# Storing the finished rows of an expert chunk ahead of the gather on GpSimd's queue

## The chip, the cores and the metric

The kernel runs on one core of one Trainium2 chip. The metric is the device time of one execution in microseconds (us). An execution takes in the whole inference step. Before the change the median of 3 runs is 1736.83 us (1732.17 to 1738.75). Profiles show one execution, whose span from the first to the last instruction is given beside its own time.

## The reference

One layer of a streaming encoder over 2176 tokens (2048 of a prompt, 8 streams of 16 new frames) of width 1024, all in 32-bit floats:

```
h = RMSNorm(x);  z = h @ w_in  -> [u_A | v_A | x_B | g_B], 512 columns each
A = u_A * (W_s LN(v_A) + b)                    gating inside 128-frame chunks
B = RG-LRU(causal conv4(x_B)) * gelu(g_B)      a recurrence over time
x = x + concat(A, B) @ w_out
h2 = RMSNorm(x)
x = x + sum over the 2 chosen experts e of  gate_e * (silu(h2 Wg_e) * (h2 Wu_e)) Wd_e
y = RMSNorm(x)
```

A router picks one of 4 groups for a token and then 2 of its 8 experts: 4352 pairs of token and expert over 32 experts. An expert's three matrices are 1024x512, 1024x512 and 512x1024, 2 MB each, 6 MB in all.

## The kernel before

**Two stages.** The first (some 840 us) goes through the tokens in groups of 256: mixer, output product, router. It leaves for every token the row h2 in DRAM (`h2_rows`), the row x in DRAM (`acc_rows`, with a mark behind it that says whether one expert has been added already), and for each expert the list of its tokens with their weights (`slot_table`). The second stage, the expert stage, works through chunks. A chunk is up to 180 slots of one expert; there are sizes 180, 156, 140, 132 and 128, worked off from the largest to the smallest, 32 chunks in this run. The change lies in this stage alone.

**One chunk q, engine by engine.** The engines run loops of their own over q and are held together by semaphores only.

- TensorE (`chunk`, L994): gate and up products of chunk q (L1000, 128 matmuls), then the transposes of the rows gathered for chunk q + 1 (`columns`, L977 to L987, from the tile `xg`, which the profile calls `ri`), which wait until both halves of the gather are in, then the down product (L1012, 64 matmuls), then transposes back into rows (L1021). TensorE runs these in this order; nothing is taken ahead of a waiting instruction.
- ScalarE (`chunk`, L1149): the silu, the squares of the rows finished for chunk q - 1 (L1147), copies out of PSUM.
- VectorE (`chunk`, L1562): the gating product (L1566); after the second of four, `add_rows` (L1550) adds the accumulator rows `part` to the weighted result rows `ysb` of chunk q - 1, half by half, and makes the row numbers for storing: a token that gets its last expert goes to the output, every other row number is moved out of bounds, so that it isn't stored. After the first copy of the down product comes `norm_rows` (L1556, L1559): it waits until the last store of y has landed (`y_stored`), makes `idx_y`, and writes the normalised rows, half 0 into `yfin[0]` (in `gate_sb`) and half 1 into `yfin[1]` (`xcT`).
- SyncE loads the expert matrices for chunk q + 2: gate and up as soon as the gate and up products of q are done, down after the down product.
- GpSimd issues all DMAs with row lists (indirect DMAs). They go to one software queue (q0); the weights go to another (q1). Each indirect DMA comes in two halves of up to 90 rows. Its loop, L760 to L787, does in this order: scatter the sums of chunk q - 1 to `acc_rows` (L766), half by half, each half behind `added`; wait for the gather of the pass before, load the index list for the next gather (`load_index`, L705); `roots` (L731, 1/sqrt of the mean square for the norm); wait for the landing of that scatter; copy the index list into `idx_out`; `fetch_rows` (L725, L727) loads the accumulator rows for chunk q; `row_numbers`; `gather` (L687, L689) loads the h2 rows of chunk q + 2; `load_index` of `idx_nx`; and last `store_rows` (L740, L746), the scatter of the normalised rows to y, both halves behind one wait for both norms.

**Order by carries.** Between two operations that share data on GpSimd stands a small op, `carry` (L372), a 128x1 multiply that waits for a counter and raises it (`carried(n)`, L709 to L712). A loop pass uses 7 of them, so the counts are 7q + 1 to 7q + 7. The same helper is used in the first stage, so the profile's L372 mixes both.

**What is behind the waiting instruction.** GpSimd works through its list in order. What stands behind `store_rows` waits with it.

**The end.** After the loop `roots` and `store_rows` run once more for the rows of the last chunk.

Of the kernel before, what the change touches and what calls it, by code (L numbers as in the profile page):

```python
# [121 lines left out]
def hymba_step(nc, a):  # L122

    with ExitStack() as ctx:  # L124
# [3 lines left out]
        def sem(name):  # L128
            return ctx.enter_context(nc.semaphore(name))
# [84 lines left out]
        n = len(SIZES) * NW  # L214
# [123 lines left out]
        yfin_ready = sem("yfin_ready")  # L338
# [9 lines left out]
        def wait_full(eng, seg, it, job):  # L348
            eng.wait_ge(psum_full[JOBS.bank(seg, job)], JOBS.before(seg, it, job) + 1)
            return ps[JOBS.bank(seg, job)]  # L350
# [17 lines left out]
        def carry(eng):  # L368


            n = next(pads)
            return eng.tensor_tensor(pad[:, n:n + 1], mhalf[:, 0:1], mhalf[:, 0:1], ALU.mult)  # L372
# [214 lines left out]
        def _(pool):  # L587
# [99 lines left out]
            def gather():  # L687
                for h in range(2):
                    pool.indirect_dma_start(xg[:, h, :], None, h2_rows,  # L689
                                            bass.IndirectOffsetOnAxis(ap=idx_in[:, h, 0:1], axis=0),  # L690
                                            bounds_check=NTOK - 1, oob_is_err=False).then_inc(xg_loaded, 16)
# [11 lines left out]
            chunks = pool.value_load(plan[0:1, 2 * P + len(SIZES) - 1:2 * P + len(SIZES)], min_val=2 * len(SIZES), max_val=P - 2)  # L703

            def load_index(q, dst, s):  # L705
                row = pool.value_load(plan[0:1, bass.ds(q + P, 1)], min_val=0, max_val=NE * SLOTS)  # L706
                load_index_at(row, dst, s)

            def carried(n):  # L709

                pool.wait_ge(moe_carry, n)  # L711
                carry(pool).then_inc(moe_carry, 1)  # L712
# [12 lines left out]
            def fetch_rows():  # L725
                for h in range(2):
                    pool.indirect_dma_start(part[:, h, :], None, acc,  # L727
                                            bass.IndirectOffsetOnAxis(ap=idx_out[:, h, 0:1], axis=0),
                                            bounds_check=NTOK - 1, oob_is_err=False).then_inc(part_loaded, 16)

            def roots(n):  # L731

                pool.wait_ge(ysq_ready, 2 * n + 3)
                carried(7 * n + 3)
                nc.gpsimd.tensor_scalar(rstd[0:HF, 0:2], ssq[0:HF, 0:2], 1.0 / D, EPS, ALU.mult,  # L735
                                        ALU.add).then_inc(yms_ready, 1)
                pool.wait_ge(yms_ready, n + 1)
                nc.gpsimd.tensor_tensor(rstd[0:HF, 0:2], rstd[0:HF, 0:2], mhalf[0:HF, 0:2], ALU.pow).then_inc(yrs_ready, 1)  # L738

            def store_rows(n, c):  # L740

                pool.wait_ge(iy_ready, n + 1)
                pool.wait_ge(yfin_ready, 2 * n + 2)
                carried(c)
                for h in range(2):
                    pool.indirect_dma_start(a["y"], bass.IndirectOffsetOnAxis(ap=idx_y[:, h, 0:1], axis=0),  # L746
                                            yfin[h], None,
                                            bounds_check=NTOK - 1, oob_is_err=False).then_inc(y_stored, 16)

            def row_numbers(n):  # L750

                nc.gpsimd.tensor_copy(tok2[:, :, 0:1], idx_out[:, :, 0:1]).then_inc(tok_link, 1)  # L752
                pool.wait_ge(tok_link, n + 1)
                nc.gpsimd.tensor_tensor(tok2[:, :, 1:2], tok2[:, :, 0:1], far[:], ALU.add).then_inc(tok_ready, 1)
# [5 lines left out]
            with pool.Fori(0, chunks) as q:  # L760

                pool.wait_ge(ia_ready, q + 1)
                for h in range(2):
                    pool.wait_ge(added, 2 * q + 1 + h)
                    carried(7 * q + 1 + h)
                    pool.indirect_dma_start(acc, bass.IndirectOffsetOnAxis(ap=idx_a[:, h, 0:1], axis=0),  # L766
                                            ysb[:, h, :], None,
                                            bounds_check=NTOK - 1, oob_is_err=False).then_inc(part_stored, 16)
                pool.wait_ge(xg_loaded, 32 * q + 64)
                load_index(q + 2, idx_in, ix_loaded)  # L770
                roots(q)

                pool.wait_ge(nx_loaded, 16 * q + 16)
                pool.wait_ge(part_stored, 32 * q + 32)
                carried(7 * q + 4)
                nc.gpsimd.tensor_copy(idx_out[:], idx_nx[:]).then_inc(io_ready, 1)  # L776
                pool.wait_ge(io_ready, q + 1)
                carried(7 * q + 5)
                fetch_rows()
                row_numbers(q + 1)  # L780

                pool.wait_ge(ix_loaded, 16 * q + 48)
                wait_full(pool, "chunk", q, "xT3")
                carried(7 * q + 6)
                gather()
                load_index(q + 1, idx_nx, nx_loaded)
                store_rows(q, 7 * q + 7)  # L787
            carried(7 * chunks + 1)
            carried(7 * chunks + 2)
            roots(chunks)  # L790
            store_rows(chunks, 7 * chunks + 4)
            pool.wait_ge(xg_loaded, 32 * chunks + 64)
            pool.wait_ge(nx_loaded, 16 * chunks + 16)
            pool.wait_ge(part_stored, 32 * chunks)
# [837 lines left out]
```

## Time and profile before

| | |
|---|---|
| median of 3 runs | 1736.83 us |
| the profiled execution's own time | 1733.57 us |
| its span | 1732.0 us |
| TensorE matmuls busy | 1653.5 us (95% of the span) |
| TensorE weight loads busy | 1420.2 us (82%), beside the matmuls |
| VectorE busy | 819.7 us (47%) |
| ScalarE busy | 411.8 us (24%) |
| GpSimd busy | 604.7 us (35%) |
| hardware DMA queue q1 (weights, x) | 309.40 MB, 53.9% of the 16 engines' span |
| software DMA queue q0 (row lists) | 54.10 MB, 11.1% |

The busy table is an average over both stages. An engine's time that lies beside another's costs nothing, so a saving or a delay on GpSimd counts only where another engine waits for what GpSimd issues. The views used below are: windows (busy time of each engine, and the DMA engines' share, in a stretch of time), waits (who waited for whom), timeline (instructions in order of time, each with the idle time before it and what ended that), and DMA issues (median time from issue to landing). Waits that the profile calls "issue" have no event that it shows.

### The profile page before, as it was taken

The page shows a single profiled execution, that of the slowest core. Times are in us where ns is not written, and L with a number is a line of the kernel's source. Part 1 is how long each engine was busy: PE and PEld are TensorE (multiplying, and loading weights), DVE is VectorE, ACT ScalarE, POOL GpSimd, SP SyncE. Part 2 cuts the span into 40 slices and gives each one's busy share as a digit, 9 for nine tenths or more (in the row PEclk, how much of TensorE's full clock was granted, in tenths as well). Part 3 has the DMA queues.
Part 4 walks back from the last instruction along what each step waited for, and adds up shares of the span by engine and source line. Part 5 has one row for each costly group of instructions (what it writes and reads, how often), then busy time and mean ns, then how long its engine had stood idle before and what let it go on. Part 6 is the DMA issues. An engine that isn't in the chain of part 4 may idle for free. (4 is left out here: it accounts for less than half of the span.)

```text
span 1732.0 us, 29966 instructions
## 1 busy us (share of the span) xinstructions
PE 1653.5 (95%) x10514; PEld 1420.2 (82%) x10514; DVE 819.7 (47%) x2088; ACT 411.8 (24%) x867; POOL 604.7 (35%) x954
## 2 busy tenths in 40 slices
PE   7889999999999999998599999999999999999993
PEld 5657676776767676766599999999999999999993
DVE  3646665666657565666333333333333334343433
ACT  2313131322314141313022121212212221222121
POOL 1501111110101011111245454545455555555664
PEclk9999999999999999999699999999999999999997
DMA  9580523324241506065678889889999999999961
GB/s 293 195 292 28 167 76 125 117 97 145 71 172 43 200 4 227 1 201 145 217 236 277 258 284 289 288 279 297 290 312 314 312 311 326 325 315 311 319 218 34
DMA packets 169460, 364.11 MB, mean 210 GB/s; under 512 B 39590, under 2 KB 42567, under 8 KB 166088
## 3 DMA queue, kind: packets, MB, share of 16 engines
q1 hardware_dynamic: 136520, 309.40, 53.9%
q0 software_dynamic: 32896, 54.10, 11.1%
q8 instruction: 30, 0.49, 0.1%
q14 instruction: 14, 0.11, 0.0%
HBM read 337.21 MB, written 70.37 MB: 235 GB/s over the span
## 5 line engine op out<-in xcount | busy, mean ns | idle before, releaser
L372 POOL TENSOR_TENSOR pad<-mhalf 128x1 f32<-128x1 f32 x296 | 113.1, 382 | 923.0 <-DVE slot L1461 236.0
L1000 PE MATMUL ps<-w_out_sb,w_in_sb 128*128 128x156 f32 (+4 forms) x3072 | 394.2, 286 | 1.4 <-ACT w_out_sb L1139 1.4
L1000 PEld LDWEIGHTS ps<-w_out_sb,w_in_sb 128*128 128x128 f32 x3072 | 386.0, 190 | 1.6 <-issue 1.6
L821 PE MATMUL ps<-cols_sb,w_in_sb 128*128 128x256 f32 (+1 forms) x1728 | 360.6, 369 | 0.7 <-ACT cols_sb L1055 0.7
L821 PEld LDWEIGHTS ps<-cols_sb,w_in_sb 128*128 128x128 f32 x1728 | 313.6, 191 | 43.9 <-issue 3.8
L1566 DVE TENSOR_TENSOR w_out_sb<-ps,w_out_sb 128x128 f32<-128x128 f32 (+4 forms) x128 | 39.4, 308 | 373.7 <-ACT w_out_sb L1152 373.6
L1152 ACT ACTIVATE w_out_sb<-ps 128x128 f32<-128x128 f32 (+4 forms) x128 | 37.2, 291 | 468.7 <-PE ps L1000 468.7
L900 PE MATMUL ps<-w_out_sb,cols_sb 128*128 128x512 f32 x320 | 140.0, 592 | 1.9 <-issue 1.9
L1000 PE MATMUL ps<-w_out_sb,rows_sb 128*128 128x156 f32 (+4 forms) x1024 | 136.9, 285 | 0.0
L1012 PE MATMUL ps<-w_out_sb,w_in_sb 128*128 128x156 f32 (+4 forms) x1024 | 130.6, 288 | 0.6 <-DVE w_out_sb L1566 0.6
L1000 PEld LDWEIGHTS ps<-w_out_sb,rows_sb 128*128 128x128 f32 x1024 | 130.8, 189 | 0.0
L1012 PE MATMUL ps<-w_out_sb,cols_sb 128*128 128x156 f32 (+4 forms) x1024 | 129.9, 288 | 0.0
L1012 PEld LDWEIGHTS ps<-w_out_sb,w_in_sb 128*128 128x128 f32 x1024 | 127.3, 190 | 0.9 <-issue 0.8
L1012 PEld LDWEIGHTS ps<-w_out_sb,cols_sb 128*128 128x128 f32 x1024 | 127.4, 191 | 0.0
L900 PEld LDWEIGHTS ps<-w_out_sb,cols_sb 128*128 128x128 f32 x320 | 60.2, 190 | 75.0 <-issue 75.0
L845 PE MATMUL ps<-w_in_sb,cols_sb 128*128 128x512 f32 x272 | 119.9, 594 | 0.0
L1572 DVE COPY w_out_sb<-ps 128x256 f32<-128x256 f32 (+4 forms) x128 | 56.5, 453 | 133.2 <-PE ps L1012 133.2
L727 POOL DMA_INDIRECT gate_sb<-acc_rows,idx_out x66 | 87.7, 1329 | 29.4 <-issue 21.9
L845 PEld LDWEIGHTS ps<-w_in_sb,cols_sb 128*128 128x128 f32 x272 | 50.5, 190 | 57.4 <-issue 57.4
L1048 ACT ACTIVATE h2T<-rows_sb 128x1024 f32<-128x1024 f32 x34 | 35.8, 1053 | 217.4 <-DVE rows_sb L1365 186.9
L689 POOL DMA_INDIRECT ri<-h_rows,idx_in x68 | 68.9, 1014 | 41.6 <-issue 35.8
L1159 ACT COPY w_out_sb<-ps 78x512 f32<-78x512 f32 (+4 forms) x64 | 37.2, 581 | 193.1 <-PE ps L1021 193.1
(228 smaller groups left out, 1982.9 us busy)
## 6 DMA issues: line engine op xcount, KB each, us to landing
w_in_sb<-in_w_gate SPq DMA_DIRECT2D x32, 2048.0 KB, 9.2
w_in_sb<-in_w_up SPq DMA_DIRECT2D x16, 2048.0 KB, 20.3
w_in_sb<-in_w_down SPq DMA_DIRECT2D x16, 2048.0 KB, 19.6
rows_sb<-in_w_up SPq DMA_DIRECT2D x16, 2048.0 KB, 21.4
cols_sb<-in_w_down SPq DMA_DIRECT2D x16, 2048.0 KB, 19.6
w_out_sb<-in_w_out SPq DMA_DIRECT2D x31, 1024.0 KB, 6.5
w_out_sb<-w_mixed SPq DMA_DIRECT2D x23, 1024.0 KB, 5.8
rows_sb<-in_x SPq DMA_DIRECT2D x34, 512.0 KB, 4.0
```

The source lines that it names most:

```text
L372: return eng.tensor_tensor(pad[:, n:n + 1], mhalf[:, 0:1], mhalf[:, 0:1], ALU.mult)
L689: pool.indirect_dma_start(xg[:, h, :], None, h2_rows, bass.IndirectOffsetOnAxis(ap=idx_in[:, h, 0:1], axis=0), bounds_check=NTOK - 1, oob_ ...
L727: pool.indirect_dma_start(part[:, h, :], None, acc, bass.IndirectOffsetOnAxis(ap=idx_out[:, h, 0:1], axis=0), bounds_check=NTOK - 1, oob_i ...
L821: mm = pe.matmul(bank[:, cc * n:(cc + 1) * n], w_in_v[:, k, col:col + P], hT[:, k, 0:n], start=(k == 0), stop=(k == KD - 1))
L845: mm = pe.matmul(bank[:, :], hT[:, k, t * P:(t + 1) * P], w_in_v[:, k, DA:2 * DA], start=(k == 0), stop=(k == KD - 1))
L900: mm = pe.matmul(bank[:, :], lhs[:, k, :], w_q[s][:, k, :], start=(k == 0), stop=(k == 3))
L1000: mm = pe.matmul(bank[:, m * CH:m * CH + size], w[:, k, f * P:(f + 1) * P], xTm[:, k, :, 0:size // 2], start=(k == 0), stop=(k == KD - 1))
L1012: mm = pe.matmul(bank[:, k * CH:k * CH + size], wd_e[i][:, f, d:d + P], hTm[:, f, 0:size], start=(f == 0), stop=(f == KE - 1))
L1152: nc.scalar.activation(sg[:, f, 0:size], bank[:, 0:size], ACT.Silu).then_inc(sg_ready, 1)
L1159: nc.scalar.copy(ysb[0:size // 2, 0, i * BANK:(i + 1) * BANK], bank[0:size // 2, :])\
L1566: V.tensor_tensor(hTm[:, f, 0:size], bank[:, CH:CH + size], sg[:, f, 0:size], ALU.mult)\
L1572: V.tensor_copy(yT[:, 2 * j:2 * j + 2, 0:size], pair(bank, size)).then_inc(read("chunk", f"y{j}"), 1)
```

## The change

`store_rows(q)` moves from the end of GpSimd's loop pass to the place directly behind `fetch_rows` and `row_numbers`, ahead of the gather and of the load of `idx_nx`. In `store_rows` the one wait for both norms becomes a wait for each half ahead of its own scatter, and each half gets a carry of its own, as the scatter to `acc_rows` has it. A pass so uses 8 carries, and all counts go from 7q to 8q. The other engines are unchanged; so are all sizes, DMAs and buffers.

```diff
             def store_rows(n, c):
 
                 pool.wait_ge(iy_ready, n + 1)
-                pool.wait_ge(yfin_ready, 2 * n + 2)
-                carried(c)
                 for h in range(2):
+                    pool.wait_ge(yfin_ready, 2 * n + 1 + h)
+                    carried(c + h)
                     pool.indirect_dma_start(a["y"], bass.IndirectOffsetOnAxis(ap=idx_y[:, h, 0:1], axis=0),
                                             yfin[h], None,
                                             bounds_check=NTOK - 1, oob_is_err=False).then_inc(y_stored, 16)
...
-                carried(7 * q + 5)
+                carried(8 * q + 5)
                 fetch_rows()
                 row_numbers(q + 1)
+                store_rows(q, 8 * q + 6)
 
                 pool.wait_ge(ix_loaded, 16 * q + 48)
                 wait_full(pool, "chunk", q, "xT3")
-                carried(7 * q + 6)
+                carried(8 * q + 8)
                 gather()
                 load_index(q + 1, idx_nx, nx_loaded)
-                store_rows(q, 7 * q + 7)
-            carried(7 * chunks + 1)
-            carried(7 * chunks + 2)
+            carried(8 * chunks + 1)
+            carried(8 * chunks + 2)
             roots(chunks)
-            store_rows(chunks, 7 * chunks + 4)
+            store_rows(chunks, 8 * chunks + 4)
```

The remaining lines of the diff put 8 in place of 7 in the counts of `roots`, of the scatter to `acc_rows` and of the copy of `idx_out`.

## Rows read from the trace of the kernel before

**Rows 1.** Windows: stretch and its us, busy us of each engine, PEclk, DMA share, GB/s.

```profile
1223.50:1377.10 153.60, 153.60 (x1346) 153.50 (x1344) 56.59 (x102) 34.51 (x84) 86.29 (x131) 1.00 0.97 309
1377.10:1694.70 317.60, 317.17 (x2914) 316.58 (x2913) 120.75 (x221) 72.64 (x182) 186.10 (x287) 1.00 0.92 299
```

**Rows 2.** Waits of TensorE, 1377 to 1695 us: total us, times, longest.

```profile
PE ps L985 <- DMA ri<-h_rows,idx_in: 0.4, 2, 0.2
```

**Rows 3.** Timeline of TensorE, transposes of gathered rows: start, us, instruction, [idle before].

```profile
1168.47 1.24 PE L985 MATMUL ps<-ident,ri 78*128 78x78 f32 x16
1196.85 1.24 PE L985 MATMUL ps<-ident,ri 78*128 78x78 f32 x16
...
1249.27 1.16 PE L985 MATMUL ps<-ident,ri 70*128 70x70 f32 x16
...
1377.11 1.16 PE L985 MATMUL ps<-ident,ri 66*128 66x66 f32 x16
...
1475.35 1.16 PE L985 MATMUL ps<-ident,ri 66*128 66x66 f32 x16
1500.21 1.22 PE L985 MATMUL ps<-ident,ri 66*128 66x66 f32 x16 [0.21 <-DMA ri<-h_rows,idx_in]
...
1670.43 1.16 PE L985 MATMUL ps<-ident,ri 66*128 66x66 f32 x16
```

**Rows 4.** Timeline of GpSimd in the chunk that begins at 1475.35.

```profile
1479.98 0.96 POOL L372 TENSOR_TENSOR pad<-mhalf 128x1 f32<-128x1 f32 x1 [0.41 <-DMA acc_rows<-w_out_sb,idx_a]
...
1486.17 0.19 POOL L372 TENSOR_TENSOR pad<-mhalf 128x1 f32<-128x1 f32 x1
...
1488.29 1.01 POOL L689 DMA_INDIRECT ri<-h_rows,idx_in  x1 [0.30 <-issue]
1489.31 0.61 POOL L685 DMA_DIRECT2D idx_nx<-slot_table  x1
1489.92 0.23 POOL L372 TENSOR_TENSOR pad<-mhalf 128x1 f32<-128x1 f32 x1
...
1491.66 0.94 POOL L746 DMA_INDIRECT out_y<-xcT,idx_y  x1 [0.30 <-issue]
```

**Rows 5.** Timeline of VectorE in the same chunk.

```profile
1480.81 1.27 DVE L1559 SCALAR_TENSOR_TENSOR xcT<-w_out_sb,rstd,g1b 90x1024 f32<-90x1024 f32 x1
```

**Rows 6.** DMA issues, 1223.5 to 1377 and 1377 to 1680: count, median us to landing.

```profile
out_y<-xcT,idx_y POOLq DMA_INDIRECT x6, 11.1
...
out_y<-xcT,idx_y POOLq DMA_INDIRECT x12, 11.1
```

**Rows 7.** DMA issues, 1487 to 1493: us to landing.

```profile
idx_nx<-slot_table POOLq DMA_DIRECT2D x1, 1.4 KB, 11.1
...
out_y<-xcT,idx_y POOLq DMA_INDIRECT x1, 12.5
```

**Rows 8.** Timeline of GpSimd in the chunk that begins at 1249.27.

```profile
1264.53 0.95 POOL L746 DMA_INDIRECT out_y<-xcT,idx_y  x1 [0.30 <-issue]
```

**Rows 9.** Waits of VectorE, 1377 to 1695.

```profile
DVE idx_y L1556 <- DMA out_y<-xcT,idx_y: 0.7, 2, 0.4
```

**Rows 10.** Timeline of GpSimd and VectorE in the tail.

```profile
1711.52 0.95 POOL L746 DMA_INDIRECT out_y<-xcT,idx_y  x1 [0.30 <-issue]
...
1713.60 0.72 POOL L738 TENSOR_TENSOR rstd<-rstd,mhalf 90x2 f32<-90x2 f32 x1
...
1715.66 0.17 DVE L1556 CAST idx_y<-offy 90x2 uint32<-90x2 f32 x1 [5.33 <-DMA out_y<-xcT,idx_y]
...
1716.96 1.27 DVE L1559 SCALAR_TENSOR_TENSOR xcT<-w_out_sb,rstd,g1b 90x1024 f32<-90x1024 f32 x1
...
1719.22 1.02 POOL L746 DMA_INDIRECT out_y<-gate_sb,idx_y  x1 [0.63 <-issue]
```

**Rows 11.** Timeline of GpSimd, the half-by-half scatter to `acc_rows`.

```profile
1470.57 1.08 POOL L372 TENSOR_TENSOR pad<-mhalf 128x1 f32<-128x1 f32 x1 [2.63 <-DVE w_out_sb L1550]
1471.82 0.94 POOL L766 DMA_INDIRECT acc_rows<-w_out_sb,idx_a  x1 [0.18 <-DVE w_out_sb L1550]
```

More of the change, by code:

```diff
@@ L733, in roots @@
                 pool.wait_ge(ysq_ready, 2 * n + 3)
-                carried(7 * n + 3)
+                carried(8 * n + 3)
                 nc.gpsimd.tensor_scalar(rstd[0:HF, 0:2], ssq[0:HF, 0:2], 1.0 / D, EPS, ALU.mult,
@@ L764, in _ @@
                     pool.wait_ge(added, 2 * q + 1 + h)
-                    carried(7 * q + 1 + h)
+                    carried(8 * q + 1 + h)
                     pool.indirect_dma_start(acc, bass.IndirectOffsetOnAxis(ap=idx_a[:, h, 0:1], axis=0),
@@ L774, in _ @@
                 pool.wait_ge(part_stored, 32 * q + 32)
-                carried(7 * q + 4)
+                carried(8 * q + 4)
                 nc.gpsimd.tensor_copy(idx_out[:], idx_nx[:]).then_inc(io_ready, 1)
                 pool.wait_ge(io_ready, q + 1)
-                carried(7 * q + 5)
+                carried(8 * q + 5)
                 fetch_rows()
                 row_numbers(q + 1)
+                store_rows(q, 8 * q + 6)
                 pool.wait_ge(ix_loaded, 16 * q + 48)
                 wait_full(pool, "chunk", q, "xT3")
-                carried(7 * q + 6)
+                carried(8 * q + 8)
                 gather()
                 load_index(q + 1, idx_nx, nx_loaded)
-                store_rows(q, 7 * q + 7)
-            carried(7 * chunks + 1)
-            carried(7 * chunks + 2)
+            carried(8 * chunks + 1)
+            carried(8 * chunks + 2)
             roots(chunks)
-            store_rows(chunks, 7 * chunks + 4)
+            store_rows(chunks, 8 * chunks + 4)
             pool.wait_ge(xg_loaded, 32 * chunks + 64)
```

## The prediction

> **What bounds the kernel now.** Four views, in this order. The windows view first: in the last two stretches of the expert stage they are busy for 153.60 of 153.60 and 317.17 of 317.60 us, while the DMA engines are at a share of 0.97 and 0.92 [rows 1]. The reader is to see that two resources are full there, not one. The waits of TensorE next: over those 317 us it waits 0.4 us in all, twice, and both times for the gathered rows (`ri<-h_rows`) [rows 2]. A bound by TensorE with one neighbour that only just arrives is fragile. Third, TensorE's timeline: the transposes of the gathered rows (L985) mark each chunk. Between 1249.27 and 1377.11 lie 5 chunks of 25.57 us, between 1377.11 and 1670.43 lie 12 of 24.44 us [rows 3]. I call the start of these transposes C and the length of a chunk T. Last, GpSimd's timeline of one late chunk [rows 4] and the landings of its DMAs [rows 6, 7], because they tell how much room the gather has.
>
> The room is nil. In the chunk that begins at C = 1475.35 the second half of the gather is issued at 1488.29 [rows 4]. The landing of the gather is not printed, but the index load issued directly behind it at 1489.31 lands after 11.1 us, at 1500.4 [rows 4, 7], and TensorE, which needs the rows for the next C, starts at 1500.21 after an idle wait of 0.21 us for that very DMA [rows 3]. So the gather lands C + 24.9, where T is 24.44. Behind it, the second half of the y scatter is issued at 1491.66 and lands 12.5 us later, at 1504.16 [rows 4, 7].
>
> **What the change moves.** Per chunk GpSimd does the same DMAs in another order: fetch, y half 0, y half 1, gather, index load, instead of fetch, gather, index load, y, y. It adds one carry (a 128x1 op, 0.19 us [rows 4]) between the halves.
>
> - *When the gather is issued.* Before: the carry at 1486.17, the second gather half at 1488.29 [rows 4]. Two y issues go ahead. The y pair with its carry in front takes from 1489.92 (end of the index load) to 1492.60 (1491.66 + 0.94) [rows 4], 2.7 us, and the new carry some 0.2 to 0.4 more. I take 2.95 us: the second gather half would start at 1491.2, 0.4 us ahead of where the second y half started.
> - *Whether y is ready that early.* The norm of half 1 runs from 1480.81 for 1.27 us [rows 5], so both halves are finished at 1482.1; the new place of the y issues is 1486.1. The new waits pass at once, with 4 us to spare. Were that cover gone, the gather and everything behind it on GpSimd would wait too.
> - *When the gather lands.* The software queue carries fetch, gather, index load, y in turn, and they land in that turn (1500.4, then 1504.16 in this chunk [rows 4, 7]). The same transfers are queued in the same stretch, so whichever is last lands where the last one lands now. Bound from one side: the gather lands as long after its issue as now, thus 2.95 us later. From the other: it lands where y half 1 lands now, 1504.16 against 1500.4 here, 3.8 us later. Over the 12 late chunks the median of y half 1 is 11.1 us from issue to landing [rows 6], and its issue is at C + 16.3 (1491.66 less 1475.35 [rows 3, 4]), so C + 27.4. Against T = 24.44 the gather would be **3.0 us late** in a chunk; I take that.
>
> The ring rule of the Trainium skill (DMA: Bandwidth & Descriptors, Queues, rings and completion order) speaks against this change: descriptors of one ring are consumed in ring order, so a gather put behind a scatter starts behind it. The trace agrees, as the landings above keep the order of issue. By the rule the gather lands at y's present place, 3.0 us late; without it, only its later issue would count, and 3.0 would be about 2.6.
>
> - *What of it reaches the end.* TensorE stands still at L985 until the rows are there; nothing lies beside it. But a stall also moves the next gate/up stage, while the next gather is set off by GpSimd's chain, which starts at the end of the gate/up stage and at the landing of the accumulator rows (the carry at 1479.98, C + 4.6, that waited for them [rows 4]). A stall s delays C; the squares and the accumulator rows run on. So the next lateness is about 3.0 - s: mean 1.5 us a chunk. Ends: 0.6, if the queue, emptied in the stall, is quicker: in the freer chunk at C = 1249.27 y half 1 is issued at C + 15.3 [rows 3, 8], 1.0 us earlier, and an early start of the fetch can save another 0.8 to 1; and 3.0, if the whole GpSimd chain slides with the stall, since it also waits for the previous gather ahead of `load_index` and `roots`, and shares its port with the norm on VectorE.
> - *Sum over chunks.* The columns at 1377.11 to 1670.43 are 13: 13 x 1.5 = 19.5 us. The five at 1249.27 to 1352.27: issue at C + 15.3, landing 11.1 later [rows 6] makes C + 26.4 less the 0.4 by which the gather is issued ahead of y, against 25.57 [rows 3], 0.4 to 0.8 late, halved in the same way 0.3: 1.5 us. Earlier chunks are longer, as the one from 1168.47 to 1196.85, 28.4 us [rows 3]: nothing. The last two gathers are of padding and land at once: nothing.
> - *The wait of the norm for y_stored.* y lands 3 us and more earlier. VectorE waits for it 0.7 us in these chunks [rows 9] and TensorE does not feel it: nothing.
> - *The tail.* After the last matmul (1704.8) the chain is GpSimd and VectorE. Now the last loop pass issues y half 1 at 1711.52, it lands at 1715.6, and only then the last norm starts (idle 5.33 us before L1556) [rows 10]. New: y is issued at some 1706.4 and lands near 1710.6, but the gather and the index load now stand ahead of the last `roots`, which ends at 1714.3 now [rows 10] and near 1715.1 then (an index load of 0.62 and a longer lead of the gather more). The norm starts 0.6 us earlier. In the final store, the halves are given out one by one: now the first issue comes 1.0 us after both norms are done (1719.22 against 1716.96 + 1.27) [rows 10]; in the half-by-half pattern that L766 has already, the carry starts with VectorE's second half and stretches to 1.08 us, until VectorE is done, and the issue follows 0.17 us behind it [rows 11]. That is 0.7 to 0.8 us less. Together 1.3 us off.
>
> The Trainium skill (SBUF — State Buffer, SBUF: two separate sides) says why that overlap is small: a VectorE op with two SBUF inputs and a GpSimd op that reads SBUF exclude each other for the whole op. Here it agrees, 1.08 against 0.19 us [rows 4, 11]. Without such a lock the final store would gain one norm more, 1.3 us, and the sum below would be 1.3 less.
>
> **Sum.** 19.5 + 1.5 - 1.3 = 19.7 us. The profiled execution took 1733.57 us (span 1732.0), so 1753.3 for an execution like it; the median of the runs shown, 1736.83, is 3.3 us above it, which makes **1756 us** for a median.
>
> **Rivals.**
> - *Full stall.* The chain of GpSimd slides with TensorE's stall, and every late chunk pays 3.0: 13 x 3.0 + 5 x 0.6 - 1.3 = 40.7 us, 1777 us. For it: `load_index` and `roots` wait for the previous gather. Against it: the carry of 1479.98 started on the accumulator rows, which come 2 us after the last landing of the queue whatever it is.
> - *The gather gets through (not slower).* One mechanism: DMA share. With 0.92 to 0.97 the queue is late because the weights compete; a first stall of 3 us empties the rings and the rows then move faster. It needs 1.5 us less latency per chunk at T = 24.4 to be free from then on; below a loss of 8.7 us in all it counts as the same. Then 3 to 6 us for the first stalls less 1.3: 1739 us. For it: accumulator writes land faster where the share is lower. Against it: y half 1 has the same median, 11.1 us, in the stretch at 25.6 us a chunk and in the one at 24.4 [rows 6].
> - *The opposite bottleneck (faster).* If the last norm and the `y_stored` wait were what paces the loop, y ahead would bring the 0.4 us of TensorE's waits and the tail: at most 2 to 3 us, 1734. TensorE's 0.4 us name the gather, so this has little.
> - *The change does nothing*, because the order of issue does not set the order of landing: 1736. It falls with the not-slower case.
>
> **Chances.** Half stall 0.55, full stall or more than 30 us 0.23, gets through or does nothing 0.18, faster 0.04. The time is that of the half stall. One measurement of this kernel tells 0.5% (8.7 us) from no change. Slower by over 0.5% (above 1745.5): 0.80, taking a little off the half stall for its lower end of 0.6 us a chunk (8 us); same 0.17; faster 0.03. Range 1739 to 1778; the likeliest case alone 1746 to 1766.
>
> **What would show it.** Right: in the waits view TensorE's wait for `ri<-h_rows` grows from 0.4 us to some 20 us, over 12 to 18 waits of 0.5 to 3.5 us, all after 1245 us; chunks before that keep their 28.4 us; y half 1 is issued near C + 11 to 13 and lands before the gather; the index load behind the gather lands near C + 27 of the late chunks; DMA share in 1377 to 1695 falls below 0.92 for a longer stretch; the last norm starts without a DMA wait of 5 us. Wrong: waits of TensorE under 5 us; or waits that sum to 40 (then the chain slides); or a new wait of GpSimd for `yfin` ahead of the gather; or a landing of the gather less than 2 us later against C.

## The result

The changed kernel takes 1752.75 us in the median of 4 runs (1750.64 to 1754.68), the kernel before 1736.68 us in its own 4. The ratio is 1.0095, 95% interval 1.008 to 1.011: slower by some 16 us (14 to 19). The profiled execution of the changed kernel took 1750.64 us, its span is 1749.0 us against 1732.0.

Where the 17.0 us between the two spans lie can be read from the starts of the transposes (C), which are counted from 0 here: C 0 is the first and C 31 the last. Ahead of C 12 little differs but 3.4 us in the first stage, which the change does not touch: over all kernels of this study C 0 lies between 870.9 and 875.4 us, and before is the earliest. The differences are those of the unrounded times:

| stretch | before | after | difference |
|---|---|---|---|
| start to C 0 | 870.9 | 874.3 | +3.4 (not the change) |
| chunks 0 to 11 | 352.6 | 352.1 | -0.4 |
| chunks 12 to 17 (140 wide) | 153.6 | 157.6 | +4.0 |
| chunks 18 to 30 (132, 128 wide) | 317.6 | 331.1 | +13.4 |
| tail, C 31 to the end | 37.3 | 33.9 | -3.4 |

So the loop lost 17.4 us and the tail gave back 3.4: some 14 us, against 16 between the medians of several executions.

The windows of the two late stretches, as in [rows 1]: TensorE has idle time now, and the DMA share has fallen with it.

```profile
1226.41:1384.05 157.64, 154.43 (x1347) 153.53 (x1345) 56.87 (x103) 35.57 (x86) 86.39 (x138) 1.00 0.93 303
1384.05:1715.11 331.06, 318.56 (x2913) 316.39 (x2914) 120.52 (x220) 71.75 (x181) 193.84 (x300) 1.00 0.87 285
```

The waits of TensorE in the changed kernel, 1384 to 1716 us, which answer to [rows 2]: 13.6 us in 12 waits, where there were 0.4 us in 2.

```profile
PE ps L985 <- DMA ri<-h_rows,idx_in: 13.6, 12, 2.3
```

The timeline of TensorE, transposes of gathered rows, as in [rows 3]:

```profile
1384.05 1.21 PE L985 MATMUL ps<-ident,ri 66*128 66x66 f32 x16 [1.09 <-DMA ri<-h_rows,idx_in]
1410.71 1.21 PE L985 MATMUL ps<-ident,ri 66*128 66x66 f32 x16 [2.04 <-DMA ri<-h_rows,idx_in]
1435.84 1.21 PE L985 MATMUL ps<-ident,ri 66*128 66x66 f32 x16 [0.50 <-DMA ri<-h_rows,idx_in]
1461.99 1.21 PE L985 MATMUL ps<-ident,ri 66*128 66x66 f32 x16 [1.53 <-DMA ri<-h_rows,idx_in]
1486.93 1.21 PE L985 MATMUL ps<-ident,ri 66*128 66x66 f32 x16 [0.30 <-DMA ri<-h_rows,idx_in]
1513.84 1.21 PE L985 MATMUL ps<-ident,ri 66*128 66x66 f32 x16 [2.29 <-DMA ri<-h_rows,idx_in]
```

Two things are to be seen. TensorE waits at 12 of these 13 chunks, each time for the gather. And a long wait and a short one take turns (2.04, 0.50, 1.53, 0.30, 2.29): a chunk that is held up gives the next gather the time it lacked.

GpSimd in the chunk that begins at 1486.93, as in [rows 4]:

```profile
1490.68 0.19 POOL L372 TENSOR_TENSOR pad<-mhalf 128x1 f32<-128x1 f32 x1
1490.82 0.18 POOL L776 COPY idx_out<-idx_nx 90x4 uint32<-90x4 uint32 x1
...
1492.33 1.97 POOL L727 DMA_INDIRECT gate_sb<-acc_rows,idx_out  x1 [0.20 <-issue]
...
1498.30 0.95 POOL L746 DMA_INDIRECT out_y<-xcT,idx_y  x1 [0.18 <-issue]
...
1501.00 1.02 POOL L689 DMA_INDIRECT ri<-h_rows,idx_in  x1 [0.30 <-issue]
1502.04 0.61 POOL L685 DMA_DIRECT2D idx_nx<-slot_table  x1
```

The DMA issues, 1384 to 1700 us, which answer to [rows 6] (count, KB, median us to landing), with the landing of the gather printed this time:

```profile
ri<-h_rows,idx_in POOLq DMA_INDIRECT x24, 10.5
acc_rows<-w_out_sb,idx_a POOLq DMA_INDIRECT x24, 4.7
...
out_y<-xcT,idx_y POOLq DMA_INDIRECT x12, 9.0
idx_nx<-slot_table POOLq DMA_DIRECT2D x12, 1.4 KB, 10.6
```

y half 1 is issued at C + 11.4 in this chunk and lands at C + 21.0, the second half of the gather at C + 26.8. The carry ahead of the copy of `idx_out` starts at C + 3.75 and waits for no DMA; before it started at C + 4.6 behind the accumulator rows [rows 4]. That wait, 10.5 us over 1377 to 1695 in the kernel before, is gone in the changed one. Here it is before:

```profile
POOL pad L372 <- DMA acc_rows<-w_out_sb,idx_a: 10.5, 10, 2.0
```

The tail, as in [rows 10], GpSimd and VectorE (C 31 is at 1715.11):

```profile
1728.32 1.02 POOL L689 DMA_INDIRECT ri<-h_rows,idx_in  x1 [0.18 <-issue]
...
1728.41 2.50 DVE L1550 SCALAR_TENSOR_TENSOR w_out_sb<-w_out_sb,idx_out,gate_sb 90x1024 f32<-90x1024 f32 x2
...
1732.34 0.19 POOL L372 TENSOR_TENSOR pad<-mhalf 128x1 f32<-128x1 f32 x1 [0.53 <-ACT w_out_sb L1147]
...
1733.65 1.28 DVE L1559 SCALAR_TENSOR_TENSOR gate_sb<-w_out_sb,rstd,g1b 90x1024 f32<-90x1024 f32 x1 [2.66 <-POOL rstd L738]
...
1735.09 1.09 POOL L372 TENSOR_TENSOR pad<-mhalf 128x1 f32<-128x1 f32 x1 [1.48 <-DVE gate_sb L1559]
1736.38 1.06 POOL L746 DMA_INDIRECT out_y<-gate_sb,idx_y  x1 [0.21 <-DVE xcT L1559]
```

Before, GpSimd issued a y half while VectorE was in the middle of the same addition:

```profile
1707.86 2.48 DVE L1550 SCALAR_TENSOR_TENSOR w_out_sb<-w_out_sb,idx_out,gate_sb 90x1024 f32<-90x1024 f32 x2
...
1709.38 1.83 POOL L746 DMA_INDIRECT out_y<-gate_sb,idx_y  x1 [0.20 <-issue]
```

### The profile page after: what moved, and what is told of

Read it like the earlier page. It is cut to its first block and busy times, and to the rows that moved or that the text cites. A ratio compares the mean times of both kernels' runs of the same rounds, so it can differ in the third digit from the quotient of the medians.

```text
span 1749.0 us, 30033 instructions
## 1 busy us (share of the span) xinstructions
PE 1656.5 (95%) x10514; PEld 1420.9 (81%) x10514; DVE 820.7 (47%) x2088; ACT 411.9 (24%) x867; POOL 613.2 (35%) x987
## 2 busy tenths in 40 slices
DMA packets 169460, 364.11 MB, mean 208 GB/s; under 512 B 39590, under 2 KB 42567, under 8 KB 166088
## 5 line engine op out<-in xcount | busy, mean ns | idle before, releaser
L372 POOL TENSOR_TENSOR pad<-mhalf 128x1 f32<-128x1 f32 x329 | 121.8, 370 | 884.5 <-DVE slot L1461 236.0
L727 POOL DMA_INDIRECT gate_sb<-acc_rows,idx_out x66 | 96.2, 1458 | 25.0 <-issue 17.4
L1550 DVE SCALAR_TENSOR_TENSOR w_out_sb<-w_out_sb,idx_out,gate_sb 90x1024 f32<-90x1024 f32 x66 | 81.7, 1278 | 0.7
## 6 DMA issues: line engine op xcount, KB each, us to landing
w_in_sb<-in_w_up SPq DMA_DIRECT2D x16, 2048.0 KB, 17.1
```

Of the source, the lines that this page charges most:

```text
L727: pool.indirect_dma_start(part[:, h, :], None, acc, bass.IndirectOffsetOnAxis(ap=idx_out[:, h, 0:1], axis=0), bounds_check=NTOK - 1, oob_i ...
L1550: V.scalar_tensor_tensor(out=ysb[:, h, 0:D], in0=ysb[:, h, 0:D], scalar=idx_out[:, h, 1:2].bitcast(F32), in1=part[:, h, 0:D], op0=ALU.mult ...
```

## The experiments

The table sums them up. "Loop" is the time from C 12 to C 31 less that of before (471.3 us), "waits" the idle time of TensorE for gathered rows behind 1200 us, "tail" the time from C 31 to the end of the span, all three of the profiled execution. Each of these columns is one execution, and it need not be a typical one: that of e6 took 1730.78 us, 4 us under its median. The kernel before ran again beside each group of experiments (medians 1736.48 to 1736.60 us); the ratios are to those runs.

| kernel | median us | ratio (95%) | loop | waits | tail |
|---|---|---|---|---|---|
| before | 1736.68 | | 0 | 0.4 | 37.3 |
| changed | 1752.75 | 1.0095 (1.008 to 1.011) | +17.4 | 15.7 | 33.9 |
| e1 split alone | 1736.04 | 0.9996 (0.9986 to 1.0006) | +0.2 | 0.5 | 36.2 |
| e2 move alone | 1754.99 | 1.0116 (1.0097 to 1.0135) | +18.0 | 16.0 | 34.8 |
| e3 one half ahead | 1740.59 | 1.0016 (1.0007 to 1.0026) | +5.1 | 4.3 | 35.1 |
| e5 gather delayed, old order | 1740.97 | 1.0026 (1.0016 to 1.0035) | +2.8 | 2.7 | 38.2 |
| e4 new order, y rows skipped | 1743.54 | 1.0049 (1.0034 to 1.0065) | +9.3 | 6.8 | 34.1 |
| e10 the same again | 1743.40 | 1.0043 (1.0029 to 1.0057) | +7.4 | 6.3 | 34.0 |
| e8 old order, y rows skipped | 1734.49 | 0.9994 (0.9985 to 1.0004) | -1.0 | 0.0 | 35.0 |
| e9 new order, no y DMA | 1729.78 | 0.9959 (0.9945 to 0.9973) | +0.6 | 0.9 | 28.5 |
| e6 new order in the last pass only | 1734.85 | 0.9988 (0.9979 to 0.9997) | -0.3 | 0.2 | 34.5 |
| e7 the same, padding loads left out | 1733.46 | 0.9983 (0.9974 to 0.9992) | -0.6 | 0.0 | 33.5 |

### e1: the split alone

The diff is against the changed kernel.

```diff
                 row_numbers(q + 1)
-                store_rows(q, 8 * q + 6)
...
                 load_index(q + 1, idx_nx, nx_loaded)
+                store_rows(q, 8 * q + 7)
```

> The split of the y scatter into two waits and two carries alone (8 carries a pass), at the old place behind the gather and the index load. Theory (the gather is late because the y scatter stands ahead of it in time and in the queue): the loop is as before, TensorE waits 0 to 3 us in all for the gathered rows, the last store starts its first half 0.7 us earlier against the norms, time 1735 to 1737 us. Rival (the split is what costs: the added carry and wait hold GpSimd in each pass): 1745 us or more, with the loop longer per chunk.

The loop is as before, and the tail is 1.1 us shorter. The added carry and wait cost nothing that can be measured; the rival is out. This run also prints what the kernel before does not, the time from issue to landing of the gather in the old order (1380 to 1680 us):

```profile
ri<-h_rows,idx_in POOLq DMA_INDIRECT x24, 10.0
```

The second half of the gather, taken by itself, lands at C + 22.0 to 25.0 over the chunks 18 to 29, C + 23.6 in the mean, where a chunk takes 24.4 us.

### e2: the move alone

Against the kernel before; `store_rows` keeps its one wait and one carry.

```diff
                 fetch_rows()
                 row_numbers(q + 1)
+                store_rows(q, 7 * q + 6)
...
                 gather()
                 load_index(q + 1, idx_nx, nx_loaded)
-                store_rows(q, 7 * q + 7)
```

> The move alone: both y halves behind one wait and one carry, ahead of the gather. Theory: as the changed kernel, TensorE waits 15 to 20 us for the gathered rows, 1751 to 1754 us; one carry less brings the gather 0.2 to 0.4 us forward, which is 0.1 to 0.2 us a chunk over 18 chunks, so at most 3 us less than the changed kernel; the last store lacks the 0.7 us. Rival (the split costs): 1737 us.

The whole loss is here. The median lies 1 us above the range that was given: the missing carry, which was to bring up to 3 us back, buys nothing that can be seen. TensorE's waits over the chunks behind 1200 us:

```profile
PE ps L985 <- DMA ri<-h_rows,idx_in: 16.0, 16, 2.1
```

Of the tail, the move alone takes off 2.5 us, the split alone 1.1, both together 3.4.

### e3: one half ahead

Against the changed kernel.

```diff
-                store_rows(q, 8 * q + 6)
+                store_rows(q, 8 * q + 6, (0,))
...
                 gather()
                 load_index(q + 1, idx_nx, nx_loaded)
+                store_rows(q, 8 * q + 7, (1,))
```

> y half 0 ahead of the gather, half 1 behind the gather and the index load, each with its carry. Half the dose. Theory: the gather is issued some 1.4 us later against the start of the chunk's transposes than before, and lands about half as late as in the changed kernel, so TensorE waits 6 to 9 us for it and the time is 1742 to 1746 us. Rival (any y issue ahead of the gather trips the same stall, a threshold): 1751 us or more. Rival (only the landing of y half 1, the last of the queue, counts): 1737.

1740.6 us lies below the range of the theory: half the dose costs 5.1 us of the loop, not 9. The second gather half is issued at C + 13.1 in most chunks, between before (11.8 to 12.9) and changed (13.7 to 14.1 plus the stall), and the first 0.8 us or so of lateness falls into room that the mean chunk still has (e1: landing at C + 23.6 against 24.4). The cost is not proportional. It is also no threshold that any y issue trips.

### e5: the gather delayed in the old order

Against the kernel before.

```diff
                 carried(7 * q + 6)
+                for idle in (g2b, wsT, wsTs, lngb, lnbb):
+                    nc.gpsimd.memset(idle[:], 0.0)
                 gather()
```

> The order of before, but with five memsets of tiles that nobody reads any more (128x1024 and four of 128x512) on GpSimd ahead of each gather: about as much time as the two y issues take, 2.5 to 3 us, and no DMA. Theory A (only the later issue of the gather counts, the y rows in the queue don't): the gather lands 2.5 to 3 us later and the time is that of the changed kernel, 1750 us or more. Theory B (the rows of y ahead in the queue are what delays the gather; it is served when the queue is through with what stands ahead): with only the fetch ahead, the latency of the gather shrinks by most of what its issue lost, TensorE waits under 6 us, 1737 to 1742 us.

GpSimd around the gather of a late chunk, C = 1478.78. The memsets put the second half of the gather at C + 14.4:

```profile
1488.90 0.95 POOL L786 MEMSET g2b<- 128x1024 f32 x1
...
1493.22 1.01 POOL L689 DMA_INDIRECT ri<-h_rows,idx_in  x1 [0.30 <-issue]
```

```profile
PE ps L987 <- DMA ri<-h_rows,idx_in: 2.7, 5, 1.0
```

The gather is issued as late as in the changed kernel, and TensorE waits 2.7 us, not 15.7. Theory B is borne out: added by itself, the later issue costs little, and the larger part of the loss comes only when the y scatter stands ahead too.

### e4, e8, e10: the y rows skipped

In the loop the scatter's bound is row 0, so that its rows are skipped: these three kernels leave the rows of y that are finished inside the loop out of the output. e4 and e10 are the changed kernel with this edit, e8 is the kernel before with the same bound.

```diff
-                store_rows(q, 8 * q + 6)
+                store_rows(q, 8 * q + 6, 0)
```

> The changed kernel, order and all, but inside the loop the y scatter has its bound set to row 0, so that GpSimd issues both halves as ever and hardly a row is written (the rows of y finished inside the loop are left out of the output; the store behind the loop is whole). Theory (rows of y ahead in the queue delay the gather): the issue times stay within 0.5 us, the gather lands some 3 us earlier against its issue than in the changed kernel, TensorE waits under 4 us for it, 1733 to 1741 us. Rival (the two issues ahead delay it, rows or not): TensorE waits 10 us or more, 1747 us or more.

> Control to the run above: the order of before, with the same rows of y left out of the output. Theory: the kernel before has no stall to lose, 1733 to 1737 us; the run above differs from this one by what the order alone costs, under 4 us less 1 to 3 us of the tail. Rival (fewer bytes in all speed the loop): 1730 us or less, and then the run above owes its time to that.

1743.5 us lies between the two forecasts of e4; both were wrong. The control e8 came as forecast, so fewer bytes do not explain it: without the y rows the order still costs 9 us (1743.5 less 1734.5), with them 16. The page shows what had been overlooked. First the changed kernel, then e4:

```profile
DMA packets 169460, 364.11 MB, mean 208 GB/s; under 512 B 39590, under 2 KB 42567, under 8 KB 166088
```

```profile
DMA packets 169460, 355.69 MB, mean 204 GB/s; under 512 B 41646, under 2 KB 44623, under 8 KB 166088
```

The number of packets is the same to the last one. 2056 of them have become small, and 8.42 MB are gone: 4.1 KB each, one row. A row beyond the bound is not left out of the queue, it goes through it as a small packet. That called for one more run.

### e9: no y DMA at all

The changed kernel again without the rows of y finished in the loop; VectorE waits on `y_gone` in place of `y_stored`.

```diff
-                store_rows(q, 8 * q + 6)
+                pool.wait_ge(iy_ready, q + 1)
+                for h in range(2):
+                    pool.wait_ge(yfin_ready, 2 * q + 1 + h)
+                    carried(8 * q + 6 + h)
+                    for idle in ((g2b, lngb), (wsT, wsTs))[h]:
+                        ins = nc.gpsimd.memset(idle[:], 0.0)
+                    ins.then_inc(y_gone, 1)
```

> The changed kernel, but inside the loop the two y scatters are not issued at all: in their place stand memsets of about the same time (the rows of y finished inside the loop are left out). The bound-to-row-0 version left 1743.5 us, though it wrote hardly a row; its queue still had as many packets as ever, the missing rows as small ones. Theory (the packets of the y scatter in the software queue ahead of the gather are what is left there): TensorE waits 2 to 5 us for gathered rows, 1736 to 1740 us, about what the delayed gather in the old order costs. Rival (the time that GpSimd spends ahead of the gather is what is left): as with the bound to row 0, 7 us of waits or more, 1742 to 1745 us.

> The version with the y scatter bound to row 0 once more, on the same chip as the one without any y scatter, since the two may be only a few us apart: both theories say 1742 to 1745 us.

The page and the waits of e9:

```profile
DMA packets 162292, 355.66 MB, mean 206 GB/s; under 512 B 34479, under 2 KB 37456, under 8 KB 158920
```

```profile
PE ps L993 <- DMA ri<-h_rows,idx_in: 0.9, 2, 0.5
```

7168 packets fewer than in e10, hardly a byte fewer, and the loop is 6.8 us shorter (+0.6 against +7.4). Of these 7168 only 2056 had carried a row in the changed kernel; the others were small there already. TensorE's waits, 0.9 us, put the rival out: GpSimd's time ahead of the gather, alone, costs next to nothing here.

The forecast, 1736 to 1740 us, was missed all the same. Most of the rest of the 13.6 us between the medians is the tail, 28.5 against 34.0 us, and the difference lies behind the last instruction that the timeline shows. The last issue of y, e9 first, then e10:

```profile
1722.44 0.95 POOL L748 DMA_INDIRECT out_y<-xcT,idx_y  x1 [0.18 <-issue]
...
1726.99 0.95 POOL L746 DMA_INDIRECT out_y<-xcT,idx_y  x1 [0.18 <-issue]
```

That is C + 22.9 and C + 22.8, and both land 3.8 to 3.9 us later; then the span of e9 ends after another 1.9 us, that of e10 after 7.3. What fills this time is open. It is nothing of the loop, so these 5.4 us of e9's lead over the kernel before are not shown to be a gain of the order.

One blemish stays. In chunks ahead of which nothing stalled, the second gather half is issued at C + 13.9 to 14.2 in e9 and at C + 14.5 in e4 and e10, so 0.3 to 0.6 us of the later landing is issue time. How the 6.8 us divide between that and the small packets is open; e5, issued at C + 14.4 in the mean of the chunks 18 to 29 with nothing of y ahead, lost 2.8.

So the 17.4 us of the loop come in three layers, each with one thing more ahead of the gather: time alone +0.6 (e9; +2.8 in e5, where y rows follow behind the gather), with the packets of the scatter +7.4 to +9.3, with their rows +17.4. The medians, less what the tails differ by, give the same order: 2.0 us (e9), 3.5 (e5), 10.1 and 10.3 (e10, e4), 19.5.

The landings of the second half of the gather say why the layers are so unequal. Means over the chunks 18 to 29, in us from C; e1 stands for the old order:

| kernel | issued | lands |
|---|---|---|
| e1 old order | 12.9 | 23.6 |
| e9 time ahead | 14.0 | 24.1 |
| e10 with small packets | 14.2 | 24.6 |
| changed, with rows | 14.0 | 25.5 |

From the old order to the changed kernel the gather comes 1.9 us later, 1.1 by its issue and 0.8 by a longer way from issue to landing. The first 0.8 us of any lateness meets no waiting TensorE. So a cause seems small when it is added first and large when it is added last: that the queue costs more than the time holds for this sequence of runs. The reverse, y ahead in the queue and the gather issued as early as before, was not run.

### e6 and e7: the new order in the last pass alone

The loop runs to the last pass but one in the old order; the last pass is written out behind it. VectorE writes the last pass's number into the plan. In the last pass `store_rows` stands behind `row_numbers`, in halves; e7 alone leaves out there `load_index` of `idx_in` (shown), the gather and the load of `idx_nx`.

```diff
-            with pool.Fori(0, chunks) as q:
+            with pool.Fori(0, end) as q:
+                expert_pass(q, False)
+            expert_pass(end, True)
...
+                if not last:
+                    load_index(q + 2, idx_in, ix_loaded)
```

> The old order in all passes but the last; the last pass is written out behind the loop with the new order and the split, as is the final store. VectorE writes one number more into the plan (the last pass's number). Theory: the loop keeps the time of before (TensorE waits under 2 us for gathered rows), the tail from the last transposes on is that of the changed kernel, 33.9 us in place of 37.3: 1733 to 1734 us, 0.15 to 0.2% faster than before. Rival (the shorter tail of the changed kernel came from the looser loop ahead of it): 1736 to 1737 us.

> As the last-pass version, and the last pass leaves out what nobody reads: the index load and gather for a chunk behind the end, and the load of idx_nx. Theory: in the changed kernel the last roots waited for the squares of ScalarE, not for GpSimd, so leaving these out brings little: tail 33 to 34 us, 1732.5 to 1734 us. Rival (GpSimd's issues hold the tail): a further 2 us less than the last-pass version.

Both are faster than either kernel, by 0.12% (0.03 to 0.21) and 0.17% (0.08 to 0.26) against the kernel before: the loop of the one with the tail of the other, 34.5 and 33.5 us against 37.3. The medians lie 0.9 us above what e6 was given and inside what e7 was. The two are 1.4 us apart in the medians, with intervals that overlap, so whether the padding loads are worth leaving out is not settled.

## Why the prediction was right

It named the time (1756 against 1752.75), the place and the mechanism; the sizes of its terms were off. By its steps:

- *Bound.* The named wait is the one that grew, from 0.4 us [rows 2] to 13.6 us in the same stretch, and e1 and e2 put the whole loss on the gather's place. But "the room is nil" was read from one of the two chunks in which TensorE already waited. In e1 the gather lands 0.8 us ahead of its need in the mean, and in the trace of before the index load behind it lands at C + 23.9 in the mean of the chunks 18 to 29, where the prediction has C + 25.
- *When the gather is issued.* Forecast C + 15.9 for C free of a stall. In the late chunks it was C + 13.7 to 14.1 (once 16.7), in the chunks of 140 without a stall ahead C + 14.6. The 2.95 us between the gather's old and new place in the chain is nearly right: where GpSimd waits for no DMA, the second half moved by 2.7, from C + 11.8 to C + 14.5. What failed is the start of the chain: the carry at C + 4.6 that waits for the accumulator rows was taken over as it stood. With y ahead, less is left in the queue when the accumulator rows are written; they land after 4.7 us, not 6.2, and the wait of 10.5 us vanished. It is not only the stalls of TensorE that do this: in e8, old order and no stall, but hardly a row of y, they land after 5.0 us and the wait is 0.6. This gain, 1.1 us in most late chunks, was not in the sum.
- *When it lands.* The gather behind y lands after y, as forecast from the order of the landings. It takes 11.4 us from issue to landing in the mean of the chunks 18 to 29, and the forecast had 11.5 (C + 15.9 to C + 27.4). So the landing at C + 25.5 in place of C + 27.4 is the earlier issue and nothing else. The ring order of the Trainium skill (DMA: Bandwidth & Descriptors, Queues, rings and completion order) fits these runs: e5 and e9, with nearly the same issue time and nothing of y ahead, have 2.7 and 0.9 us of waits against 15.7. The forecast that without the rule 3.0 us would shrink only to 2.6 was too small a difference for that.
- *Half of the lateness reaches TensorE.* The waits that alternate fit it: two neighbours sum to 1.5 to 3.1 us, 2.1 in the mean. The late chunks cost 13.4 us over 13, 1.03 each against 1.5 forecast, because the lateness to be halved was some 2 us and not 3.0; the free start of the chain is the reason that the trace shows.
- *The chunks of 140.* 4.0 us against 1.5. Chunk 12, which the sum had at nothing, cost 1.3: it has a hiccup of some 2 us, between the two gather issues in before and between the two y issues now (C + 17.1 for half 1 of the gather), and there lateness and hiccup add. Chunk 17 cost another 1.3: it was counted with 25.57 us, but takes 24.84 in before and so has less room.
- *The tail.* 3.4 us against 1.3. The split alone gave 1.1 (forecast 0.7), the move alone 2.5 (forecast 0.6). The step that failed is "the gather and the index load now stand ahead of the last `roots`": they did, but the gather's first half came 0.1 us ahead of VectorE's addition and was not stretched, GpSimd was through at 1731.8 and waited 0.53 us for ScalarE's squares. `roots` ended at C + 18.5, where it had been at C + 19.6, and the wait for the landing of y was gone.

The terms are 19.5 forecast and 13.4 seen in the late chunks, 1.5 and 4.0 in the middle, -1.3 and -3.4 in the tail. The sum of 19.7 is 5.6 too large against the traces and 3.6 against the medians; that the middle was too small takes 2.5 off the first term's error, and that part of the closeness is luck. The signs held but for two. The waits are 15.7 us in 15 waits, in place of some 20. And the index load behind the gather lands at C + 25.7 in the mean, not near C + 27, which is 1.8 us later than before: "less than 2 us later against C" had been named as a sign of being wrong. It came true because C itself now moves with each stall and the chain starts earlier, while the loss is where it was forecast; the sign was set too tight. The rivals fell by e1 and e2 (the move slows, the split does not) and by the alternation (a chain that slides whole would have cost 3 us in each chunk).

## What to carry to other kernels

What stands ahead of a transfer in a shared queue can cost it more than the time to issue it: here +17.4 us against +0.6 to +2.8 in the loop. Before an order is changed, look which landing an engine on the critical path already touches, however short the wait; 0.4 us in two waits became 15.7. One chunk with a wait does not show the room of the others: read the landing in all of them. Where a new order helps only at the end, give it to the last pass alone. And a scatter that skips rows by a bound still sends a packet for each: count packets, not bytes, in a queue that is full.

## What the runs showed of the hardware

- Skipped rows of an indirect DMA pass through the queue as packets: 169460 packets with and without them, 2056 more under 512 B, 8.42 MB less. With the packets gone (7168 fewer) the loop was 6.8 us shorter, at 0.3 to 0.6 us earlier issue a chunk.
- A scatter in the queue delays not only what is behind it in the same pass: with y ahead of the gather the scatter to `acc_rows` of the next pass landed after 4.7 us in place of 6.2; with hardly a row of y in the queue and the old order it was 5.0 (e8).
- An issue of GpSimd that started 0.1 us ahead of a VectorE op with two inputs in SBUF ran its usual 1.02 us (1728.32 above); one that started 1.5 us behind the start of that op, before the change, took 1.83 us (1709.38). That it is the order of the two starts that decides rests on this pair and was not tested.
